# Modulation blocks moved from the up-projection loops to norms, attention and recurrent rounds of a two-layer hybrid step

## The edit

Of the 55 blocks in up-projection loops, 11 (layer 0, first half) stay. The others are spread over named places: four each after the sum of squares of four norms, twelve beside attention in each layer, two after each of the first two recurrent rounds and three before the gates (layer 0), one ahead of the second up half and five between the tiles of the output projection (layer 0). The columns are formed by two transposes of the rows, whose four partial sums VectorE reduces; the bias is added when the modulation is taken over. Before the first layer, the first weight block is loaded ahead of the last two modulation blocks, and the first reciprocal is taken earlier. The constants that the transposes need load first, the small weights load one stage earlier, and GpSimd starts on the table of attention biases once the norm is done.

```diff
-ADA_AT = {(0, "up00"): 8, (0, "up01"): 8 + HALF, (0, "mix"): 8 + FT, (0, "up10"): 36,
-          (1, "up00"): 36 + HALF, (1, "up01"): 36 + 2 * HALF, (1, "mix"): 36 + 3 * HALF}
-NEXT = [36 - 8 - FT, 72 - 36 - 3 * HALF]
...
+ADA_PT = [
+    {"up00": (8, HALF), "mid": (19, 1), "n1": (20, 4), "attn": (24, 12), "rw": (36, 4), "gn": (40, 3), "out": (43, 5),
+     "n2": (48, 4)},
+    {"n0": (52, 4), "n1": (56, 4), "attn": (60, 12)}]
+assert sum(n for pts in ADA_PT for _, n in pts.values()) + ADA0 == DEPTH * ADA
+
+
+PROLOGUE = [("ada", i) for i in range(6)] + [("first", 0)] + [("ada", i) for i in range(6, ADA0)]
+PRO_AT = [at for at, (kind, _) in enumerate(PROLOGUE) if kind == "ada"]
...
+    def ada(name):
+        return [("ada_" + name, ADA_PT[layer][name][1])] if name in ADA_PT[layer] else []
+
+    if "up00" in ADA_PT[layer]:
+        up00 = [("up00", 2 * HALF - 1)]
+    else:
+        up00 = [("up00a", 1)] + ada("n0") + [("up00", HALF - 1)]
+    ffn0 = up00 + [("down00", KT)] + ada("mid") + [("up01", HALF), ("down01", KT)]
+    ffn1 = [("up10a", 1)] + ada("n2") + [("up10", HALF - 1), ("down10", KT), ("up11", HALF), ("down11", KT)]
     mix = [(name, 1) for q in range(6) for name in (f"gate{2 * q}", f"gate{2 * q + 1}", f"branch{q}")]
-    return (ffn0 + [("proj", 7), ("kr", 1), ("v", 2)] + mix[:1] + [("ada_next", NEXT[layer])] + mix[1:]
-            + [("out", 4)] + ffn1)
+    if "out" in ADA_PT[layer]:
+        out = [("out0", 2), ("ada_out0", 2), ("out2", 1), ("ada_out2", 2), ("out3", 1), ("ada_out4", 1)]
+    else:
+        out = [("out0", 2), ("out2", 1), ("out3", 1)]
+    return (ffn0 + [("proja", 1)] + ada("n1") + [("proj", 6), ("kr", 1), ("v", 2)] + mix[:1]
+            + ada("attn") + ada("rw") + ada("gn") + mix[1:] + out + ffn1)
...
-                    if name == "down01":
+                    if name == "up01":
...
+            def sumsq(layer, n, bank=6, parts=(0, 1)):
+
+
+                if 0 in parts:
+                    pe.wait_ge(sq_added.sem, sq_added.at(layer, 6 * n + KT - 2))
+                    mm(ps[:, bank, 0:TOK], ones, sq_sum, start=True, stop=False)
+                if 1 in parts:
+                    pe.wait_ge(sq_ready.sem, sq_ready.at(layer, 8 * n + KT))
+                    mm(ps[:, bank, 0:TOK], ones, sq[:, (KT - 1) % 2, :], start=False, stop=True
+                       ).then_inc(ss_psum.sem, 1)
 
             def piece_of(layer, n, shift=0):
 
@@ -453,13 +498,12 @@
                               w[:, t * 256:(t + 1) * 256], start=t < 4, stop=t >= 4)
                 last.then_inc(ada_psum.sem, 1)
 
-            def ada_cols(chunk, src, out, slot):
+            def ada_cols(chunk, src, out, slot, behind=0):
 
                 pe.wait_ge(rows_ready.sem, chunk + 1)
-                pe.wait_ge(mod_done.sem, chunk + 1)
+                pe.wait_ge(mod_done.sem, chunk + 1 - behind)
                 for j in range(2):
-                    last = mm(out[:, 2 * j:2 * j + 2], src[:, j * P:(j + 1) * P],
-                              C("pick"), start=True, stop=True)
+                    last = nc.tensor.transpose(out[:, j * P:(j + 1) * P], src[:, j * P:(j + 1) * P], ident)
                     last.then_inc(*((slot_free[slot].sem, 1) if j == 0 else (cols_ready.sem, 1)))
...
+            def norm_gap(layer, n, place, at_layer):
+
+                sumsq(layer, n, parts=(0,))
+                first, count = ADA_PT[at_layer].get(place, (0, 0)) if at_layer < DEPTH else (0, 0)
+                blocks = ada_blocks(at_layer, place) if count else []
+                for c in range(count + 1):
+                    if c < count:
+                        if c == 1:
+                            pe.wait_ge(down_free.sem, down_free.at(layer, 16 * (1 + n // 2) if n != 2 else 16))
+                        ada_rows(block_of(blocks[c]), ps[:, BUBBLE[c], 0:256])
+                    if c == 0:
+                        sumsq(layer, n, parts=(1,))
+                    else:
+                        ada_cols(first + c - 1, bubble_rows[c - 1], ps[:, BUBBLE[c - 1], 256:512],
+                                 blocks[c - 1] % SLOTS, c - 1)
+
             def ffn(layer, f, hcount):
+                place = f"n{2 * f}"
+                gap = sum(ADA_PT[layer].get(place, (0, 0)))
                 for half in range(2):
                     name = f"up{f}{half}"
...
                         pair(0, 0, hcount)
+                        if gap:
+                            pe.wait_ge(mod_done.sem, gap + 1)
                         pair(0, 1)
...
-                        sumsq(layer, 1 + 2 * f)
+                        if f == 0:
+                            norm_gap(layer, 1, "n1", layer)
+                        else:
+                            norm_gap(layer, 3, "n0", layer + 1)
...
-                        j, step = divmod(n, 4)
-                        if n == 1:
-                            pe.wait_ge(bonus_done.sem, bonus_done.at(layer, 1))
-                        if step == 1 and j < NEXT[layer]:
-
-                            pe.wait_ge(mod_done.sem, ADA_AT[layer, "mix"] + j + 1)
-                            ada_rows(block_of(AT[layer]["ada_next"] + j), ps[:, 7, 0:256])
-                        if step == 3 and j < NEXT[layer]:
-                            ada_cols(ADA_AT[layer, "mix"] + j, rows_next, ps[:, 7, 256:260],
-                                     (AT[layer]["ada_next"] + j) % SLOTS)
+                    if n == 1:
+                        pe.wait_ge(bonus_done.sem, bonus_done.at(layer, 1))
                     if 2 <= n <= NJ + 1:
                         turn(n - 2)
                     if n >= 3:
                         weigh(n - 3)
+                    first, count = ADA_PT[layer]["attn"]
+                    if n % 2 and n // 2 < count:
+
+                        pe.wait_ge(mod_done.sem, first + n // 2 + 1)
+                        ada_rows(block_of(ada_blocks(layer, "attn")[n // 2]), ps[:, 7, 0:256])
+                    if n and n % 2 == 0 and n // 2 <= count:
+                        ada_cols(first + n // 2 - 1, rows_next, ps[:, 7, 256:512],
+                                 ada_blocks(layer, "attn")[n // 2 - 1] % SLOTS)
...
+                    if rd < 2 and "rw" in ADA_PT[layer]:
+
+                        first, blocks = ADA_PT[layer]["rw"][0] + 2 * rd, ada_blocks(layer, "rw")[2 * rd:2 * rd + 2]
+                        for c in range(2):
+                            ada_rows(block_of(blocks[c]), ps[:, (6, 1)[c], 0:256])
+                        for c in range(2):
+                            ada_cols(first + c, (rows_third, rows_first)[c], ps[:, (6, 1)[c], 256:512],
+                                     blocks[c] % SLOTS, c)
...
+                if "gn" in ADA_PT[layer]:
+
+                    first, blocks = ADA_PT[layer]["gn"][0], ada_blocks(layer, "gn")
+                    for c in range(len(blocks) + 1):
+                        if c < len(blocks):
+                            ada_rows(block_of(blocks[c]), ps[:, (6, 7, 2)[c], 0:256])
+                        if c:
+                            ada_cols(first + c - 1, bubble_rows[c - 1], ps[:, (6, 7, 2)[c - 1], 256:512],
+                                     blocks[c - 1] % SLOTS, c - 1)
 
                 first_tiles(layer, PA["gate0"], hB, 16, [ps[:, z, 0:TOK] for z in range(2)])
...
+            def gap_rows(layer, place):
+                first, count = ADA_PT[layer].get(place, (0, 0))
+                for c in range(count):
+                    ada_rows(first + c, bubble_rows[c], ps[:, BUBBLE[c], 0:256])
...
             for layer in range(DEPTH):
-                split_through(layer, 1)
+                if layer:
+                    split_through(layer, 1)
+                    gap_rows(layer, "n0")
                 shift(layer, 0, 0, hA)
                 ffn(layer, 0)
+                gap_rows(layer, "n1")
                 shift(layer, 1, 8, hA)
...
             def ada_cols(chunk, src):
                 dve.wait_ge(cols_ready.sem, chunk + 1)
-                v.tensor_tensor(mod_all[:, 4 * chunk:4 * chunk + 4], src, C("ada_b")[:, 4 * chunk:4 * chunk + 4],
-                                ALU.add).then_inc(mod_done.sem, 1)
+                parts = src.rearrange("p (j q c) -> p j c q", j=2, q=4)[:, :, 0:2, :]
+                v.tensor_reduce(mod_all[:, 4 * chunk:4 * chunk + 4].rearrange("p (j c) -> p j c", c=2),
+                                parts, AX, ALU.add).then_inc(mod_done.sem, 1)
 
             def take_mod(layer, first, end):
 
                 dve.drain()
...
-                v.tensor_copy(mod[:, 16 * first:16 * end],
-                              mod_all[:, layer * 144 + 16 * first:layer * 144 + 16 * end])
+                at = slice(layer * 144 + 16 * first, layer * 144 + 16 * end)
+                v.tensor_tensor(mod[:, 16 * first:16 * end], mod_all[:, at], C("ada_b")[:, at], ALU.add)
...
+            def gap_cols(layer, place):
+                first, count = ADA_PT[layer].get(place, (0, 0))
```

(133 more changed lines are left out.)

71 lines of the change are left out of this document (39 added, 32 removed).

## The computation

```python
def _layer(x, cond, lp, cache):
    mod = (jax.nn.silu(cond) @ lp['ada_w'] + lp['ada_b'])[:, None, :]
    sh1, sc1, g1, shm, scm, gm, sh2, sc2, g2 = jnp.split(mod, N_MOD, axis=-1)
    h = _rmsnorm(x, lp['norm_g'][0]) * (1 + sc1) + sh1
    x = x + 0.5 * g1 * _swiglu(h, lp['ffn_wg'][0], lp['ffn_wu'][0], lp['ffn_wd'][0])
    h = _rmsnorm(x, lp['norm_g'][1]) * (1 + scm) + shm
    mix, new_cache = _mixer(h, lp, cache)   # neighbourhood attention, RWKV-7, latent attention
    x = x + gm * mix
    h = _rmsnorm(x, lp['norm_g'][2]) * (1 + sc2) + sh2
    x = x + 0.5 * g2 * _swiglu(h, lp['ffn_wg'][1], lp['ffn_wu'][1], lp['ffn_wd'][1])
    return x, new_cache
```

## Baseline

| what | value |
|---|---|
| median of 3 runs | 2377.31 us (2377.27 to 2384.89) |
| profiled execution | 2384.12 us, span 2382.3 us |
| TensorE (PE) busy | 2200.0 us, 92% |
| VectorE (DVE) busy | 1113.3 us, 47% |
| ScalarE (ACT) busy | 844.2 us, 35% |
| GpSimd (POOL) busy | 146.2 us |
| DMA | 297.35 MB, mean 125 GB/s |
| share of the chain that ended last | PE 84%, DVE 9%, ACT 2%, issue 2% |
| mean granted TensorE clock | 0.953 |

### One profiled run, no edit

One profiled execution on the slowest core, in us unless ns is written; L12 is line 12 of the kernel. 1 busy time (PEld: TensorE's weight loads), 2 busy tenths in 40 slices (PEclk: granted clock), 3 DMA queues, 4 the chain that ended last, 5 costly groups with the idle time before them and its releaser, 6 DMA issues.

```text
span 2382.3 us, 33138 instructions
## 1 busy us (share of the span) xinstructions
PE 2200.0 (92%) x13296; PEld 1985.7 (83%) x13296; DVE 1113.3 (47%) x1769; ACT 844.2 (35%) x1378; POOL 146.2 (6%) x150
## 2 busy tenths in 40 slices
PE   5999998898888998999989999898988889999997
PEld 3999997755777898999979999895567778899997
DVE  2343344565555445344453433537555554444444
ACT  3332334333224235333343333443422333343333
POOL 1000002001220000000000000300022200100001
PEclk7999999969998999999999999999799999999999
DMA  6554562311001343543235445622100023423422
GB/s 245 212 191 189 212 254 97 116 59 54 4 1 53 129 154 128 216 168 132 100 131 213 175 176 201 230 99 82 55 1 3 1 106 124 151 97 103 153 102 76
DMA packets 43957, 297.35 MB, mean 125 GB/s; under 512 B 4865, under 2 KB 6209, under 8 KB 14529
## 3 DMA queue, kind: packets, MB, share of 16 engines
q1 hardware_dynamic: 42336, 294.83, 33.3%
q10 hardware_dynamic: 1504, 0.95, 0.1%
HBM read 293.24 MB, written 2.52 MB: 124 GB/s over the span
## 4 chain that ended last, share of the span: by engine, by line
PE 84%; DVE 9%; ACT 2%; issue 2%; DVEq 1%; DMA 0%; ACTq 0%; POOLq 0%; SPq 0%
PE ps L409 21%; PE ps L410 21%; PE ps L411 21%; PE ps L712 3%; PE ps L838 3%; PE ps L452 3%; PE ps L776 2%; PE ps L643 2%; DVE w_lo L1129 1%; PE ps L612 1%; PE ps L718 1%; PE ps L461 1%; PE ps L695 1%; ACT w_hi L902 1%; PE ps L625 1%
## 5 line engine op out<-in xcount | busy, mean ns | idle before, releaser
L1129 DVE TENSOR_TENSOR w_lo<-ring,w_hi 128x1024 fp32r<-128x1024 f32 (+3 forms) x408 | 454.9, 1117 | 867.3 <-ACT w_hi L902 867.0
L902 ACT ACTIVATE w_hi<-ring 128x1024 fp32r<-128x1024 f32 (+3 forms) x408 | 395.1, 970 | 804.9 <-PE ps L411 631.3
L409 PE MATMUL ps<-hA_hi,w_hi 128*128 128x384 f32 x1776 | 612.5, 345 | 55.2 <-DVE hA_lo L1115 46.7
L410 PE MATMUL ps<-hA_lo,w_hi 128*128 128x384 f32 x1776 | 603.3, 340 | 0.0
L411 PE MATMUL ps<-hA_hi,w_lo 128*128 128x384 f32 x1776 | 603.1, 340 | 0.0
L409 PEld LDWEIGHTS ps<-hA_hi,w_hi 128*128 128x128 f32 x1776 | 339.2, 191 | 84.8 <-issue 74.2
L410 PEld LDWEIGHTS ps<-hA_lo,w_hi 128*128 128x128 f32 x1776 | 339.4, 191 | 0.3
L411 PEld LDWEIGHTS ps<-hA_hi,w_lo 128*128 128x128 f32 x1776 | 338.9, 191 | 0.0
L409 PE MATMUL ps<-hid_hi,w_hi 128*128 128x384 f32 x704 | 237.0, 337 | 0.0
L410 PE MATMUL ps<-hid_lo,w_hi 128*128 128x384 f32 x704 | 236.6, 336 | 0.0
L411 PE MATMUL ps<-hid_hi,w_lo 128*128 128x384 f32 x704 | 236.6, 336 | 0.0
(11 more groups left out here) (235 smaller groups left out, 2513.0 us busy)
## 6 DMA issues: line engine op xcount, KB each, us to landing
ring<-wstream SPq DMA_DIRECT2D x224, 1024.0 KB, 4.8
ring<-wstream SPq DMA_DIRECT2D x64, 704.0 KB, 4.2
small<-small_d SPq DMA_DIRECT2D x2, 3976.0 KB, 14.1
const<-const_d SPq DMA_DIRECT2D x1, 2056.0 KB, 9.1
x<-x_d SPq DMA_DIRECT2D x1, 1536.0 KB, 14.6
out_y<-x SPq DMA_DIRECT2D x1, 1536.0 KB, 5.1
const<-const_d SPq DMA_DIRECT2D x1, 387.0 KB, 3.4
out_k<-big ACTq DMA_DIRECT2D x2, 128.0 KB, 2.2
```

Source lines behind the costliest of these rows:

```text
L409: mm(out, stat_[0], mov[0], start=start, stop=False)
L410: mm(out, stat_[0], mov[1], start=False, stop=False)
L902: A(w_hi[:, m % 2, 0:c1 - c0], ring[:, slot, c0:c1], ACT.Copy).then_inc(hi_ready.sem, 1)
L1129: v.tensor_tensor(w_lo[:, m % 2, 0:c1 - c0], ring[:, slot, c0:c1], w_hi[:, m % 2, 0:c1 - c0], ALU.subtract).then_inc(split_ready.sem, 1)
```

## A guess before measuring

TensorE was taken to set the pace where work leaves: -57 (up projections) +10 (norms) +7 (recurrent rounds, group norm) +28 (attention) -3 (transposes, bias table) = -15 us, about 2362 us, range 2336 to 2384 us.

## On the chip

Change in run time: -1.3%.

The changed kernel takes 2349.36 us (median of 4 runs, 2342.12 to 2361.29) against 2380.27 us before (4 runs, 2377.27 to 2384.89): a ratio of 0.9874 with a 95% interval of 0.9839 to 0.9910, faster by about 31 us. Its profiled execution took 2344.39 us.

What follows compares the result with a forecast made beforehand.

Steps and rivals of the forecast that it cites:

- The main cause: Up projections: 38 blocks at 1.51 us each leave stretches where TensorE is busy, -57 us.
- The mis-sized term: Beside attention: fifteen more blocks at 1.9 us each cost 28 us, half of the gain given back.
- the weak step: Beside attention: no gap, as TensorE is busy all the time, so a block costs 1.5 to 3.0 us.
- The norms: Four norms take sixteen blocks; ScalarE copies all four rows before the first shift: 2.5 us a norm, 10 us.
- Recurrent rounds and group norm: Seven blocks go there, where single waits reach 6.6 us and 3.2 us; charged 7 us.
- The prologue: The part before the first layer: stays even, no gain or loss.
- The columns by transposes: Modulation blocks: transposes in place of column products, together with the later bias table, save about 3 us.
- the later bias table: Table of attention biases made later: together with transposes in place of column products, saves about 3 us.
- The strongest counter-case: All attention at half clock, its 15 blocks cost 45 us, each norm grows 5 us: +12, 2389 us; slower 0.17.

## Looking back

### Why the prediction was right, and which term was mis-sized

**The main cause is the one forecast.** TensorE is the engine that ends the up-projection stages, and a modulation block standing between its tiles lengthens them by its whole length. The prediction took 38 blocks at 1.51 us, 57 us, out of stretches where TensorE is busy. In the traces the up stages became 62.1 us shorter and the output projection, which took five of the blocks, 7.2 us longer: 55 us net. For example layer 0's second up half fell from 107.39 to 91.85 us when its 11 blocks left, 1.41 us a block, while the first half, which kept its 11 blocks, only went from 110.8 to 109.4 us. The 1.51 us was read from one costly block; eight others of its loop cost 1.43 us. No run moved these blocks back alone, so this part rests on the stage times of two traces. The direction (faster) and the range (2336 to 2384 us) were right; the measured median is 2349.36 us, ratio 0.9874 (0.9839 to 0.9910), 31 us gained where 15 were forecast, so the forecast was about half the gain. Some 5 of the 31 us seem to be granted clock and not the change of work: at the same mean clock of 0.957 one execution of the changed kernel took 2354.3 us and three later executions of the kernel before 2378.9 to 2381.4 us, 25 to 27 us apart. That is an estimate from four executions.

**The mis-sized term is attention.** The prediction charged 28 us for 15 more blocks there, at 1.9 us each, because TensorE showed no idle time beside attention and half of it ran at half clock (1.2 of 2.4 GHz). In the pair of traces the two attention stretches together became 1.9 us longer. Two things had been left out of that charge, and each has a run behind it. By these runs the place is the larger, 16 us against some 7 us for the clock.

- *The place.* The change also moves a block inside an iteration, from between scores and transposes to behind the weighing. With that alone undone the kernel took 2364.97 us, 15.6 us more than with the change, and at the same clock of 0.85 an attention took 77.4 instead of 67.0 us, since the block's rows waited up to 1.4 us for VectorE in front of the transposes that everything else needed: 18.9 us of such waits in 22 places, against 0.9 us in three with the change. At the old place the two attentions took 152.3 us with all 24 blocks, 26.5 us more than the 125.8 us before with nine. So the charge of 28 us was about right for the place that it assumed; the change does not use that place. I read the diff as more blocks and not as blocks elsewhere in the iteration.
- *The clock.* I held it fixed. With the row products of all 24 attention blocks left out, the clock in the two attentions fell to 0.68 and 0.70, and they took 63.9 and 62.7 us against 60.6 and 67.0 us with the products; the kernel took 2340.21 us, 9 us less and not the 26 us that 24 x 1.07 us would be. In the kernel before, 15 added sets of such products, with nothing else changed, raised the clock there from 0.76 and 0.75 to 0.92, and the kernel took 2387.75 us, 9 us more and not the 16 us of the products. The mean clock of all executions moved the same way: about 0.960 with the change and 0.953 without those products, 0.9575 before and 0.9614 with products added. So added products beside attention pay part of their price by a higher clock. The Trainium skill ("TensorE: Matmul & The Clock Gate", part 1, What's actually happening) puts it as "the default state is throttled, and activity releases the throttle"; the granted clocks above agree in direction.

As a check on size: the changed kernel's attentions took 60.6 us with 4 us at half clock and 67.0 us with 20, or 0.39 us for each us at half clock; at 20 us the two without row products would take about 56 us, so 12 blocks cost some 11 us at equal clock, 0.9 us a block. That is an estimate from four stretches.

That TensorE was "busy all the time" was the weak step. At half clock the row read 10.00 us busy of 10.00 with 31 products in it, 27 of them attention's; at the same place, at full clock, the changed kernel put 38 of attention's products, 32 row products and four transposes of blocks into 9.90 us. The Trainium skill ("Trainium Kernel Development and Optimization", Performance Expectations) calls matmul busy time a bad metric because matmuls are pipelined, and names the share of weight loads as a good one. The share of weight loads does not tell these two stretches apart either, 5.76 us of 10 against 5.57 us; the granted clock of 0.50 against 1.00 does.

**The norms came out near their charge, for another reason.** The prediction charged 10 us for four norms, as ScalarE copies four rows before it shifts, and read 46.7 us of idle TensorE as time in these norms. Only 30.0 of the 46.7 us lie there; 9.5 us lie before the first projection and 6.9 us in a norm without blocks. The four gaps from reciprocal to first tile grew by 13.7 us. But with the fourth block's products taken from data already landed they went back to 5.5 to 5.8 us, as before the change, and the kernel took 2331.91 us: the copies cost nothing there, the wait for the fourth block's load does. A ring of four slots holds the next stage's first weights and three blocks; the fourth is fetched only when the first weights are split, in the middle of the norm.

**The small terms.** Recurrent rounds and group norm were charged 7 us and took 8.1 us more in the pair of traces. The prologue was called even, but the first tile starts 7.8 us earlier: root, split and reciprocal no longer stand behind the last block. With the old order put back the tile started at 50.1 us again instead of 43.0 us, yet that kernel took 2347.28 us, no more than with the change, so in the total these 7 us were not shown; its executions drew a higher granted clock (mean 0.966 against 0.960), which can hide them. The columns by transposes save 0.12 us a block; of the later bias table nothing could be seen, and it was not tried alone.

**The other side.** The strongest counter-case, attention stuck at half clock and each norm 5 us longer, did not come: half-clock time in attention fell from 31 us in each layer to 4 and 20 us in the traces, and a norm grew by 3.4 us.

### What to carry to other kernels

Work moved off a stage that TensorE ends was worth its full length here; its price at the new place is read from what stands behind it in that engine's order, so look at the place inside the iteration and not only at the busy share. Where the granted clock of the new place is below 1.00, added TensorE work may lift it, as it did here from 0.76 and 0.75 to 0.92, so a price worked out at the old clock can be too high. When blocks are streamed into a gap through a small ring, see which slot the last of them uses and what frees it: here that wait, and not the work, made four norms 14 us longer.

### What the runs showed of the hardware that was not expected

TensorE stayed at half clock in attention although the profile shows it busy nearly all the time: 31 us in each layer before the change, 41 and 38 us with it but without its row products, 10 us in each layer of the kernel before with more row products beside it. The same program drew different amounts in different executions and layers: the changed kernel's attention, the same in three profiled kernels, ran at 0.97 and 0.85 in the changed kernel itself, at 0.94 and 0.94 with the old prologue, and, in the kernel whose norms do not wait for the fourth block (stretch: length, busy us of PE, PEld, DVE, ACT and POOL with instructions, PEclk, DMA share, GB/s),

```profile
468.20:535.10 66.90, 65.98 (x444) 37.18 (x444) 35.64 (x119) 27.91 (x85) 0.00 (x0) 0.85 0.51 181
1611.40:1678.40 67.00, 66.03 (x444) 37.32 (x444) 34.91 (x118) 27.89 (x85) 0.00 (x0) 0.85 0.53 181
```

at 0.85 in both. The pair of attentions so takes 122.5 to 133.9 us, a spread of 11 us, against 125.8 us in the one profiled execution before: the growth of 1.9 us in the pair of traces could as well have come out between -3 and +8 us, and is far from 28 us in any case. The spread is enough to hide a 7 us gain elsewhere and is over half of the changed kernel's own spread of 19 us (2342.12 to 2361.29 us); those four executions had mean granted clocks of 0.963, 0.965, 0.957 and 0.954 in order of their times. What made an execution draw one clock and not another is not shown.
